# Three projection tiles of 8 to 24 columns: from 24 split matmuls to eight plain fp32 matmuls on four column strips

## What was changed

`pe_few` gives way to `pe_few_columns`. The gain is multiplied into the few columns of weights (one VectorE product) and not into the activations; the moving operand is the fp32 residual `xT` itself. Feature tile `kk` goes to column strip `kk % 4` of the array, so the bank holds four partial sums on partitions 0, 32, 64 and 96, two feature tiles in each. They are added by the next matmul: in layer 1 `w_alpha` stands four times in its operand, in layers 2 and 3 the transposes become products with `k.fold`, a matrix of four stacked identities. In layer 3 the eight products with `g_final`, which overwrite `xT`, move behind the read-out of the narrow tile.

```diff
-def pe_few(k, pe, t, weights):
+def pe_few_columns(k, pe, t, w):
     if t >= 8:
         pe.wait_ge(k.tile_free.sem, k.tile_free.at(t - 7))
     for kk in range(8):
-        _, mm = pe_three(k, pe, bank(k, t)[:, :], [w[:, kk, :] for w in weights],
-                         (k.h_hi[:, kk, :], k.h_lo[:, kk, :]), kk == 0, kk == 7)
+        j = kk % 4
+        mm = pe.matmul(bank(k, t)[32 * j:32 * j + 32, :], w[:, kk, :], k.xT[:, kk, :], start=(kk < 4), stop=(kk >= 4))
     mm.then_inc(k.tile_full.sem, 1)
...
+            dve.tensor_reduce(k.fold, k.ident[:, :].rearrange("p (j n) -> p n j", j=4), AX.X, ALU.add)
...
# stage_gla_in
-            sp.dma_start(w_alpha[0:16, :], a["a_w_alpha"][0]).then_inc(w_in, 16)
+            sp.wait_ge(ones_row, 1)
+            for j in range(4):
+                sp.dma_start(w_alpha[32 * j:32 * j + 16, :], a["a_w_alpha"][0]).then_inc(w_in, 16)
...
-            pool.memset(k.alrT[0:32, :], 1.0).then_inc(ones_row, 1)
-            for part in (alr_hi, alr_lo):
-                pool.memset(part[:, :, :].bitcast(F32), 0.0).then_inc(ones_row, 1)
+            pool.memset(w_alpha, 0.0).then_inc(ones_row, 1)
+            pool.memset(k.alrT[:, :], 1.0).then_inc(ones_row, 1)
+            pool.memset(alr_gained[:, :, :], 0.0).then_inc(ones_row, 1)
...
-            act.copy(alr_hi[:, :, 0:16], w_alr[:, :, :]).then_inc(alr_split, 1)
...
-            dve.tensor_tensor(alr_lo[:, :, 0:16], w_alr[:, :, :], alr_hi[:, :, 0:16].bitcast(F32), ALU.subtract)\
-                .then_inc(alr_split, 1)
+            dve.tensor_tensor(alr_gained[:, :, 0:16], w_alr[:, :, :], g_mix.unsqueeze(2).broadcast_to([P, 8, 16]), ALU.mult)\
+                .then_inc(alr_gained_ready, 1)
...
-            scaled(4, k.alrT[0:16, :])
+            dve.wait_ge(k.tile_full.sem, k.tile_full.at(5))
+            for j in range(4):
+                r = slice(32 * j, 32 * j + 16)
+                ins = dve.tensor_tensor(k.alrT[r, :], bank(k, 4)[r, :], k.rstd[r, :], ALU.mult)
+            ins.then_inc(k.tile_free.sem, 1)
...
-            pe_few(k, pe, t, (alr_hi, alr_lo))
+            pe_few_columns(k, pe, t, alr_gained)
...
-                mm = pe.matmul(bank(k, t + c // 2)[:, (c % 2) * 256:(c % 2) * 256 + 256], k.alrT[0:17, c * P:(c + 1) * P],
-                               w_alpha[0:17, :], start=True, stop=True)
+                mm = pe.matmul(bank(k, t + c // 2)[:, (c % 2) * 256:(c % 2) * 256 + 256], k.alrT[:, c * P:(c + 1) * P],
+                               w_alpha, start=True, stop=True)
...
# stage_nsa_in
-            small(2)
+            dve.tensor_tensor(wg_gained[:, :, 0:24], wg, g_row.unsqueeze(2).broadcast_to([P, 8, 24]), ALU.mult).then_inc(small_lo, 1)
...
-            freed(dve.tensor_tensor(gates_t[0:24, :], full(18)[0:24, :], k.rstd[0:24, :], ALU.mult))
+            freed(dve.tensor_tensor(gates_t, full(18)[:, :], k.rstd[:, :], ALU.mult))
...
-                mm = pe.transpose(bank(k, t)[:, tt * 24:(tt + 1) * 24], gates_t[0:24, tt * P:(tt + 1) * P], k.ident[0:24, 0:24])
+                mm = pe.matmul(bank(k, t)[:, tt * 24:(tt + 1) * 24], gates_t[:, tt * P:(tt + 1) * P], k.fold[:, 0:24],
+                               start=True, stop=True)
...
# stage_mix_in
-            dve.wait_ge(k.rstd_ready.sem, k.rstd_ready.at(2))
-            for kk in range(8):
-                dve.scalar_tensor_tensor(x(kk), x(kk), k.vec(VEC_ROWS["g_final"] + kk), k.sums[:, :], ALU.mult, ALU.mult)
             split_lo(k, dve, first + 11)
...
-            freed(dve.tensor_tensor(ab_t[0:8, :], full(10)[0:8, :], k.rstd[0:8, :], ALU.mult))
+            freed(dve.tensor_tensor(ab_t, full(10), k.rstd[:, :], ALU.mult))
+            dve.wait_ge(k.rstd_ready.sem, k.rstd_ready.at(2))
+            for kk in range(8):
+                dve.scalar_tensor_tensor(x(kk), x(kk), k.vec(VEC_ROWS["g_final"] + kk), k.sums[:, :], ALU.mult, ALU.mult)
...
-                pe.transpose(b[:, tt * 8:(tt + 1) * 8], ab_t[0:8, tt * P:(tt + 1) * P], k.ident[0:8, 0:8])
+                pe.matmul(b[:, tt * 8:(tt + 1) * 8], ab_t[:, tt * P:(tt + 1) * P], k.fold[:, 0:8], start=True, stop=True)
```

More of the change, by code:

```diff
@@ L761, in stage_front @@
     k.advance(sums_full=2, rstd_ready=2, h_rounded=4, h_ready=4, sq_ready=4, sq_added=1, tile_full=12, tile_free=12)
-def small_weights(k, name, kt, n, pad=0):
-    raw = k.scope(f"{name}_raw", [P, kt, n], F32)
-    return raw, k.scope(f"{name}_hi", [P, kt, max(n, pad)], F32R), k.scope(f"{name}_lo", [P, kt, max(n, pad)], F32R)
-def pe_few(k, pe, t, weights):
+def pe_few_columns(k, pe, t, w):
     if t >= 8:
@@ L792, in stage_gla_in @@
     k.tail_used = 512
-    w_alr, alr_hi, alr_lo = small_weights(k, "w_alr", 8, 16, P)
+    w_alr, alr_gained = k.scope("w_alr", [P, 8, 16], F32), k.scope("w_alr_gained", [P, 8, 32], F32)
     k.kbar_tok = k.tail[:, 2688:3712].rearrange("p (c i n) -> p c i n", c=C, i=2)
@@ L797, in stage_gla_in @@
     w_alpha = k.tail[:, 4752:5008]
-    alr_in, ones_row, alr_split = k.sem("alr_in"), k.sem("ones_row"), k.sem("alr_split")
+    alr_in, ones_row, alr_gained_ready = k.sem("alr_in"), k.sem("ones_row"), k.sem("alr_gained")
     w_in, logs, kb_ready, spans_built = k.sem("w_alpha_in"), k.sem("alpha_logs"), k.sem("kbar_ready"), k.sem("spans_built")
@@ L832, in _ @@
             split_hi(k, act, first + 4)
-            act.wait_ge(alr_in, 16)
-            act.wait_ge(ones_row, 3)
-            act.copy(alr_hi[:, :, 0:16], w_alr[:, :, :]).then_inc(alr_split, 1)
             act_rstd(k, act, b=7)
@@ L867, in _ @@
             split_lo(k, dve, first + 4)
-            dve.wait_ge(alr_split, 1)
-            dve.tensor_tensor(alr_lo[:, :, 0:16], w_alr[:, :, :], alr_hi[:, :, 0:16].bitcast(F32), ALU.subtract)\
-                .then_inc(alr_split, 1)
+            dve.wait_ge(alr_in, 16)
+            dve.wait_ge(ones_row, 3)
+            g_mix = k.vecs[:, VEC_ROWS["g_mix0"]:VEC_ROWS["g_mix0"] + 8]
+            dve.tensor_tensor(alr_gained[:, :, 0:16], w_alr[:, :, :], g_mix.unsqueeze(2).broadcast_to([P, 8, 16]), ALU.mult)\
+                .then_inc(alr_gained_ready, 1)
             split_lo(k, dve, first + 7)
@@ L874, in scaled @@
                 dve.wait_ge(k.tile_full.sem, k.tile_full.at(t + 1))
-                n = dst.shape[0]
                 if factor is None:
-                    ins = dve.tensor_tensor(dst, bank(k, t)[0:n, :], k.rstd[0:n, :], ALU.mult)
+                    ins = dve.tensor_tensor(dst, bank(k, t)[:, :], k.rstd[:, :], ALU.mult)
                 else:
-                    ins = dve.scalar_tensor_tensor(dst, bank(k, t)[0:n, :], factor, k.rstd[0:n, :], ALU.mult, ALU.mult)
+                    ins = dve.scalar_tensor_tensor(dst, bank(k, t)[:, :], factor, k.rstd[:, :], ALU.mult, ALU.mult)
                 ins.then_inc(k.tile_free.sem, 1)
@@ L886, in _ @@
                 scaled(2 + i, k.kT[:, i, :])
-            dve.wait_ge(ones_row, 3)
-            scaled(4, k.alrT[0:16, :])
+            dve.wait_ge(k.tile_full.sem, k.tile_full.at(5))
[3 more added lines that the diff above has]
+            ins.then_inc(k.tile_free.sem, 1)
             split_lo(k, dve, first + 11)
@@ L909, in _ @@
             pe_rstd_columns(k, pe)
-            pe.wait_ge(alr_split, 2)
-            pe_few(k, pe, t, (alr_hi, alr_lo))
+            pe.wait_ge(alr_gained_ready, 1)
+            pe_few_columns(k, pe, t, alr_gained)
             t = pe_group(k, pe, t + 1, [token_tile(k, tt, lambda w: w[:, :], 512) for tt in range(4)], rstd_by=2)
-            pe.wait_ge(w_in, 32)
+            pe.wait_ge(w_in, 80)
             for c in range(C):
@@ L1663, in stage_nsa_in @@
     pe_cols = [k.vecs[:, VEC_ROWS[n]:VEC_ROWS[n] + 16] for n in ("pe_k", "pe_v")]
-    wg, gates_t = k.scr(0, (8, 24)), k.scr(192, (512,))
-    wg_parts = [x[:, 0:8 * P].rearrange("p (k n) -> p k n", k=8) for x in kv_parts[0]]
+    wg, gates_t, wg_gained = k.scr(0, (8, 24)), k.scr(192, (512,)), k.scr(712, (8, 32))
     now = k.handoff
@@ L1674, in stage_nsa_in @@
     smalls = [(x[0][:, :], x[1][:, :], kv_all[s]) for s, x in enumerate(kv_parts)]
-    smalls.append((*[x[:, :, 0:24] for x in wg_parts], wg))
     with k.nc.Block() as block:
@@ L1690, in _ @@
             pool.memset(k.vc, 0.0).then_inc(kv_clear, 1)
+            pool.memset(wg_gained, 0.0).then_inc(kv_clear, 1)
             pool_sums(k, pool, now, range(4, 8), 7)
@@ L1729, in _ @@
                 split_lo(k, dve, first + 14 + 2 * half)
-            small(2)
+            g_row = k.vecs[:, VEC_ROWS["g_mix1"]:VEC_ROWS["g_mix1"] + 8]
+            dve.wait_ge(small_in, 64)
+            dve.wait_ge(kv_clear, 4)
+            dve.tensor_tensor(wg_gained[:, :, 0:24], wg, g_row.unsqueeze(2).broadcast_to([P, 8, 24]), ALU.mult).then_inc(small_lo, 1)
             split_lo(k, dve, first + 23)
@@ L1809, in _ @@
                 split_hi(k, act, first + 14 + 2 * half)
-            act.wait_ge(k.ring.used, first + 12)
-            small(2)
             read_out(10, 2)
@@ L1852, in _ @@
             pe.wait_ge(small_lo, 3)
```

(26 more changed lines are left out.)

## The computation

```python
# layer 1: alr has GLA_RANK = 16 columns
h = rmsnorm(x, g_mix[0])
q, k, v, r, alr, mq = split_cols(h @ w_in, [GLA_QK, GLA_QK, GLA_V, GLA_V, GLA_RANK, MEM_WIDTH])
log_a = jax.nn.log_sigmoid((alr @ w_alpha + b_alpha).astype(F32)) / GLA_TAU
# layer 2: gl has 3 * NSA_HEADS = 24 columns
h = rmsnorm(x, g_mix[1])
q, gl, mq = split_cols(h @ w_in, [NSA_WIDTH, 3 * NSA_HEADS, MEM_WIDTH])
gates = jax.nn.sigmoid(gl.reshape(B, T, NSA_HEADS, 3))
# layer 3: ga and gb have 4 columns each, 8 together
h = rmsnorm_2(x, w_norm_mix[l])
(sc_b, sc_c, sc_h, gq, gk, gv, gz, ga, gb, sq, sk, sv) = split_columns(h @ w_mix_in[l])
beta = jax.nn.sigmoid(gb.astype(f32))
g = -jnp.exp(gdn_a_log[l].astype(f32)) * jax.nn.softplus(ga.astype(f32) + gdn_dt_bias[l].astype(f32))
...
return rmsnorm_2(x, w_norm_final)
```

## Where the time went without the edit

| | |
|---|---|
| median of 3 runs | 2065.34 us (2065.14 to 2068.11) |
| the profiled execution's own time | 2068.27 us |
| its span in the profile | 2066.6 us |
| mean granted TensorE clock | 0.981 of full |
| TensorE (PE) busy | 1970.5 us, 95% |
| VectorE (DVE) busy | 1121.8 us, 54% |
| ScalarE (ACT) busy | 758.5 us, 37% |
| GpSimd (POOL) busy | 182.6 us, 9% |
| the three lines of `pe_three`, 128x512 | 2192 matmuls each, 390 to 392 ns each |

### Profiler output for the unedited kernel

One profiled execution on the slowest core, in us unless ns is written; L12 is line 12 of the kernel. 1 busy time (PEld: TensorE's weight loads), 2 busy tenths in 40 slices (PEclk: granted clock), 3 DMA queues, 4 the chain that ended last, 5 costly groups with the idle time before them and its releaser, 6 DMA issues. The chain is left out here.

```text
span 2066.6 us, 27292 instructions
## 1 busy us (share of the span) xinstructions
PE 1970.5 (95%) x10497; PEld 1604.8 (78%) x10497; DVE 1121.8 (54%) x1616; ACT 758.5 (37%) x1162; POOL 182.6 (9%) x178
## 2 busy tenths in 40 slices
PE   7999799999999897889999999999988899999998
PEld 7888588888788885558888878788777688888786
DVE  6435446656535636636556553658555457777532
ACT  7343642222324426524222232424543342222323
POOL 2201020000002004302000000200141020000001
PEclk9999999999999998999999999999999999999999
DMA  6311123232233420022332323232010122332321
GB/s 232 118 44 42 40 84 112 83 111 91 93 101 87 123 81 1 1 67 86 102 102 82 111 92 92 74 100 82 11 43 2 61 92 82 105 98 82 103 91 41
DMA packets 135399, 167.68 MB, mean 81 GB/s; under 512 B 28306, under 2 KB 102535, under 8 KB 135303
## 3 DMA queue, kind: packets, MB, share of 16 engines
q1 hardware_dynamic: 135123, 166.32, 26.0%
q10 hardware_dynamic: 180, 0.05, 0.0%
HBM read 164.24 MB, written 2.10 MB: 80 GB/s over the span
## 5 line engine op out<-in xcount | busy, mean ns | idle before, releaser
L178 PE MATMUL bank<-h_hi,w_hi 128*128 128x512 f32 x2192 | 860.3, 392 | 30.2 <-DVE h_lo L399 14.7
L179 PE MATMUL bank<-h_lo,w_hi 128*128 128x512 f32 x2192 | 855.8, 390 | 0.0
L180 PE MATMUL bank<-h_hi,w_lo 128*128 128x512 f32 x2192 | 855.7, 390 | 0.0
L142 DVE TENSOR_TENSOR w_lo<-raw,w_hi 128x1024 fp32r<-128x1024 f32 x290 | 356.9, 1247 | 617.5 <-ACT w_hi L136 617.0
L136 ACT CAST w_hi<-raw 128x1024 fp32r<-128x1024 f32 x290 | 300.7, 1047 | 641.9 <-PE bank L178 628.8
L178 PEld LDWEIGHTS bank<-h_hi,w_hi 128*128 128x128 f32 x2192 | 413.1, 188 | 123.5 <-DVE w_lo L142 19.4
L179 PEld LDWEIGHTS bank<-h_lo,w_hi 128*128 128x128 f32 x2192 | 413.1, 188 | 86.5 <-issue 1.4
L180 PEld LDWEIGHTS bank<-h_hi,w_lo 128*128 128x128 f32 x2192 | 413.0, 188 | 86.6
L1475 ACT ACTIVATE scratch<-scratch 128x512 f32<-128x512 f32 x66 | 41.7, 633 | 250.2 <-DVE scratch L1539 250.2
L301 POOL TENSOR_TENSOR tail<-keep 128x512 f32<-128x512 f32 x7 | 9.7, 1382 | 1253.0 <-ACT keep L285 1235.9
L1538 DVE SCALAR_TENSOR_TENSOR scratch<-keep,vecs,scratch 128x512 f32<-128x512 f32 x88 | 66.2, 752 | 10.2 <-DVE scratch L1537 1.2
(11 more groups left out here) (495 smaller groups left out, 1918.2 us busy)
## 6 DMA issues: line engine op xcount, KB each, us to landing
raw<-in_w_up SPq DMA_DIRECT2D x176, 256.0 KB, 3.0
raw<-in_w_down SPq DMA_DIRECT2D x44, 512.0 KB, 3.2
raw<-in_w_ffn_up SPq DMA_DIRECT2D x88, 256.0 KB, 3.3
raw<-in_w_mix_in SPq DMA_DIRECT2D x24, 512.0 KB, 3.8
raw<-in_w_ffn_down SPq DMA_DIRECT2D x22, 512.0 KB, 3.5
raw<-in_w_mem_kv SPq DMA_DIRECT2D x16, 512.0 KB, 4.9
raw<-in_a_w_in SPq DMA_DIRECT2D x16, 512.0 KB, 3.6
raw<-in_a_w_out SPq DMA_DIRECT2D x8, 512.0 KB, 4.6
```

The costliest lines, as they stand in the source:

```text
L142: dve.tensor_tensor(k.w_lo[n % RING][:, :], k.raw[n % RING][:, :], k.w_hi[n % RING][:, :].bitcast(F32), ALU.subtract)\
L178: a = pe.matmul(out, sh, mh, start=first, stop=False)
L179: pe.matmul(out, sh, ml, start=False, stop=False)
L180: c = pe.matmul(out, sl, mh, start=False, stop=last)
```

## On the chip

The edit hardly moved the run time (-0.2%).

| | before | changed |
|---|---|---|
| median of 19 runs each | 2066.57 us | 2062.39 us |
| span of the profiled execution | 2066.6 us | 2060.3 us |
| TensorE busy | 1970.5 us | 1959.5 us |
| mean granted TensorE clock | 0.981 | 0.980 |

The ratio is 0.998, 95% interval 0.9974 to 0.9986: a gain of 4.2 us in the medians, about 0.2%, where 9.5 us were forecast. The time lies above the forecast range.

What follows compares the result with a forecast made beforehand. TensorE was taken to bound the kernel where the change acts. Three tiles saving 3.3 us each give 9.9 us, less 0.4 us for longer waits: 2065.3 - 9.9 + 0.4 = 2055.8 us, range 2053.0 to 2061.5 us.

Steps and rivals of the forecast that it cites:

- The cost of a tile on four strips: Each narrow tile: eight plain fp32 matmuls in two rounds of about 1.1 us, 2.2 us instead of 5.5 us.
- What lies on the path: All three narrow tiles, the second assumed like the others: TensorE runs without idle time, so each saves 3.3 us, together 9.9 us.
- 0.4 us for all longer waits: Behind the shortened tiles: longer waits were expected to take back 0.4 us of the gain.
- The remainder of the change: Transposes become equally narrow matmuls, the rank-16 product gets only more rows, cast and subtraction become one product: small effect.
- The move of the eight scalings behind the read-out: Last mixer stage: 5.4 us of VectorE move, with a 22 us TensorE group ahead, so no wait was expected.
- The way to the other side: Narrow tiles: four strips run serially, 7.5 us a tile, about 2071 us; slower by over 0.2% had chance 0.06.
- only pairs overlap: Narrow tiles: strips overlap just two at a time, 4.0 us a tile, about 2061 us; no separate chance given.

## Review

### Why the prediction was too hopeful by more than half

**Cause.** TensorE's work in three narrow tiles shrank by about 3.7 us each, 11 us together, but the kernel gained only 4.2 us (0.2%), because the tile of layer 2 had been covering a chain on ScalarE that is as long as the tile. With the tile short, TensorE waited 3.8 us for the Gelu activations and then, in the changed kernel's trace, ran 5.2 us at half the clock. When ScalarE's Gelus and their table load were merely started earlier, all three tiles still on strips, the wait and the half clock were gone and the kernel took 2056.3 us against 2067.2 us before, a ratio of 0.995 (0.9937 to 0.9963) in place of 0.998 (0.9974 to 0.9986).

**The cost of a tile on four strips: right in kind, 0.35 us too high.** Forecast were 2.2 us a tile, taken from pairs of 64-column strips that overlapped; measured were 1.85 us from the tile's start to the next group's, so each tile of layers 1 and 3 saved 3.6 to 3.7 us of TensorE, not 3.3. Eight fp32 matmuls ran four at a time, 0.93 us for four, where one on the whole array takes 0.86 us from start to start (1331.67 to 1332.53 us in the kernel before). This is what the Trainium skill, "TensorE: Matmul & The Clock Gate", Part 3: Packing small matmuls, describes: matmuls at different tile positions run concurrently. The measured factor is 3.7 (6.9 / 1.85) for four strips; the page lists 2.38 for three. The forecast had read 0.94 us for one, from two matmuls with the way of the last through the array; the sum does not use it.

**What lies on the path: wrong for layer 2.** The forecast multiplied 3.3 us by three and took back 0.4 us for all longer waits. It looked at whether TensorE waited behind the first and the third tile before, and it did not; that the second behaves like them was assumed. It did not ask what finished while the tile ran. The answer stood in ScalarE's timeline of the kernel before:

```profile
748.57 0.16 ACT L1777 COPY keep<-bank 128x1 f32<-128x1 f32 x1 [6.86 <-DVE keep L1736]
748.75 1.28 ACT L1778 ACT_TABLE_LOAD   x1
...
751.24 0.32 ACT L1778 ACTIVATE keep<-bank,keep 128x68 f32<-128x68 f32 x1
```

These activations feed the first matmul behind the tile. They ended at 751.56 us, and that matmul started at 751.70 us: the wait was covered to within 0.14 us. ScalarE had been idle for 6.86 us ahead of them. For the last 2.5 us of these its input was there, as TensorE's transposes ended at 746.04 us:

```profile
745.63 0.41 PE L1848 MATMUL bank<-ident,keep 68*128 68x68 f32 x4
```

It still waited because it hands banks back in order, and VectorE was reading out four query tiles, 5.6 us in eight operations. Then came 1.28 us of table load and 1.5 us of Gelus. The Trainium skill, "ScalarE: Activation LUTs", What ACT_TABLE_LOAD costs, states about 1283 ns for the load and about 1380 ns of drain, 2.66 us for a switch; here the activation starts 1.29 us behind the load's start (748.75 to 750.04 us), so the trace agrees with the load and shows no drain. None of this got shorter with the tile. From the start of the tile to that matmul it had taken 5.85 us (745.85 to 751.70); with the short tile it took 5.73 us (740.69 to 746.42), 3.81 us of it idle.

**A wait costs more than its length: not in the forecast at all.** Behind the 3.8 us of idle time TensorE's granted clock was 0.50 for 5.2 us (1.2 GHz), with a matmul every 0.43 us instead of 0.23. In total the second tile went from 9.64 to 11.89 us, tile start to the thirteenth matmul of the next group: 0.12 us gained up to the first matmul behind the tile, 2.37 us lost behind it, where 3.3 us had been forecast as gain. With the idle time removed, the clock behind the same strips was 1.00, so the idle time and not the narrow strips brought it down. How much it costs differs between executions: in the trace of the kernel with only the left-over wait of layer 3 taken out, whose layer 2 is the changed kernel's, the same wait of 3.8 us was followed by 3.3 us at half the clock, and the tile took 11.08 us by the same landmarks instead of 11.89. Taking the strips back out of layer 2 alone gave 2061.0 us, ratio 0.9966 (0.9954 to 0.9978), not slower than with them.

**The remainder of the change: called small, and mostly so.** Two steps were missed. The four transposes of layer 3 (four records) turned into plain fp32 matmuls (eight records), and the way to the next group grew by 0.67 us (in layer 2 the stage's end absorbed it, its idle time fell from 3.08 to 2.49 us). And the removal of a cast on ScalarE moved a table load behind a wait: the Ln load of 1.28 us had run in idle time, and without the cast it stood behind the wait for the norm sums, whereupon TensorE waited 1.22 us for the next weight chunk. Without the left-over wait on ScalarE the load went back to idle time and TensorE's wait vanished; that kernel took 2061.9 us, ratio 0.9977 (0.9967 to 0.9986), too close to tell a gain in the total. The move of the eight scalings behind the read-out cost nothing, as forecast: the group behind the tile ran from 1361.78 us on without a wait.

**The sum.** From the steps of the traces, -3.7, +2.25, +1.3, -3.6 and +0.7 us make -3.1 us for the parts that the change touches; the measured 4.2 us (by the interval of the ratio 2.9 to 5.4 us) agrees with it. Against the forecast's terms, the three tiles gave 5.1 us where 9.9 were expected, and the rest cost 2.0 us where 0.4 were taken back. A further 1.2 us of the distance between the times is the starting point: the forecast set out from 2065.3 us, the median of three runs, and the kernel before has 2066.57 us in 19. The traced pair differs by 6.3 us because of 1.2 us at the start and 1.9 us in the attention stage that single executions do not attribute.

**The way to the other side.** That the strips run one after the other, with 2071 us, did not occur. Nor did only pairs overlap, at 4.0 us a tile: that the measured 2062.4 us lies close to the 2061 us given for that case is chance, as the tiles took 1.85 us.

### What to carry to other kernels

Before a piece of work on the bounding engine is shortened, list what the other engines finish while it runs and which of it the next instruction needs: the shortest slack (0.14 us here) is what the shortening is really worth. If the chain is late because of an order that its data do not need, such as banks handed back in turn or a table loaded on first use, start it earlier in the same edit; here that turned 0.2% into 0.5%. And when an instruction between two waits is removed, look where the table load behind it has gone.

### What the runs showed of the hardware

- Four column strips of 32 columns took four plain fp32 matmuls of 512 columns in 0.93 us, hardly longer than one on the whole array takes from start to start (0.86 us), with the weight loads, 16 of 0.11 us for eight matmuls, in the same time.
- A wait of 3.8 us on TensorE was followed by 5.2 us at clock 0.50, which cost another 2.4 us (11.89 - 5.73 = 6.16 us behind the wait, against 9.64 - 5.85 = 3.79 us before): 6.2 us in all. In another kernel's trace the same wait was followed by 3.3 us at half the clock and cost another 1.6 us (5.35 against 3.79).
- In the two kernels without the left-over wait of layer 3 the clock share in one later stretch of 28 us was 0.85 and 0.87; in the changed kernel, which has the wait, it was 0.96, but so it was in the kernel before, which has none. Half-clock stretches in places that nobody edited can hide a gain of one or two microseconds.
